# Expert rows written to one of four arrays by the rank of the choice, summed on chip, in place of an accumulating scatter

## The diff under test

- `y_acc` is replaced by `x1_rows` (the residual rows) and `y_k`, four arrays of 640 rows. Choice k of a token (its rank among the token's four) is written to row `640 * k + token`, by an indirect DMA without an add. The rank is a new bf16 column of the small table that each expert's one-hot matmul picks its rows from (6 columns become 8), and one DVE instruction makes the row number.
- The rows of the last expert, which still go through `back`, get zeros in `y_k`: GpSimd clears a buffer and scatters it.
- After that scatter has landed, four arrays of 512 rows and the 512 rows of x1 are loaded (2 MB each) into weight buffers that have come free; DVE adds tiles 2, 3 and the last addend of tile 1, GpSimd tile 0 and the rest of tile 1. The 8 sample rows are summed in a 128 x 64 layout and copied back to rows.
- The final pass takes the tiles in the order 4, 2, 0, 3, 1, after all of DVE's sums. All of the last expert's PSUM results are scaled on ScalarE (before, half of them on DVE).
- Some buffers change place, and some semaphores are merged.

```diff
+PICK = 8
+YROWS = NTILE * P
+Y_LAST = (NTILE * TOPE - 1) * P + NS - 1
+FIN_ORDER = (4, 2, 0, 3, 1)
...
-        y_acc = dram("y_acc", (NQ + CAP, D))
+        x1_rows = dram("x1_rows", (NQ + CAP, D))
+        y_k = dram("y_k", (TOPE * YROWS, D))
...
-        yf = [part(W6, slot(2) + D * t, D) if t < 4 else part(W6, slot(3), D) for t in range(NTILE)]
-        junk = part(W6, slot(3) + D, D)
+        x1_all = part(X1, 0, 4, D)
+        yf = [part(X1, D * t, D) if t < 4 else part(WR, 0, D) for t in range(NTILE)]
+        yk = [part(W7, 0, 4, D) if k == 1 else part(W6, slot((2, 0, 3, 4)[k]), 4, D) for k in range(TOPE)]
+        ys = part(XR, 512, TOPE + 1, 64)
+        junk = part(W6, slot(5), D)
...
+            sp.wait_ge(S["hTe_ready"], NE)
+            for k in range(TOPE):
+                sp.dma_start(ys[:, k, :], y_k[YROWS * k + 4 * P:YROWS * k + 4 * P + NS].rearrange("r (c x) -> (r c) x", x=64)).then_inc(S["ys_in"], 16)
+            sp.dma_start(ys[:, TOPE, :], x1_rows[4 * P:NQ].rearrange("r (c x) -> (r c) x", x=64)).then_inc(S["ys_in"], 16)
+
+            def rank_rows(k):
+                return y_k[YROWS * k:YROWS * k + 4 * P].rearrange("(t p) x -> p t x", p=P)
+
+            sp.dma_start(yk[0], rank_rows(0)).then_inc(S["y0_in"], 16)
+            sp.dma_start(x1_all, x1_rows[0:4 * P].rearrange("(t p) x -> p t x", p=P)).then_inc(S["y0_in"], 16)
+            for k in (1, 2):
+                sp.wait_ge(S["gu_free"], (NE - 1) * 3 + k)
+                sp.dma_start(yk[k], rank_rows(k)).then_inc(yk_full[k - 1], 16)
+            sp.wait_ge(S["gu_free"], NE * 3)
+            for half in (1, 0):
+                sp.dma_start(yk[3][:, 2 * half:2 * half + 2, :], rank_rows(3)[:, 2 * half:2 * half + 2, :]).then_inc(y3_full[half], 16)
+            sp.wait_ge(S["ys_step"], TOPE)
+            for r in range(NS):
+                sp.dma_start(yf[4][r:r + 1].rearrange("p (c x) -> p c x", x=64), ys[16 * r:16 * r + 16, 0, :]).then_inc(S["ys_back"], 16)
+            for n, t in enumerate(FIN_ORDER):
+                sp.wait_ge(S["fin_y"], n + 1)
                     if last and u == 1:
+                        link(po, po.memset(ysc[1][0:CAP], 0.0), "po_step", n)
+                        po.wait_ge(S["idx_kept"], e + 1)
+                        po.indirect_dma_start(y_k, bass.IndirectOffsetOnAxis(ap=idx_y[1][0:CAP, :], axis=0),
+                                              ysc[1][0:CAP], None, bounds_check=Y_LAST, oob_is_err=False).then_inc(S["zeroed"], 16)
+                        po.wait_ge(S["zeroed"], 16)
+                        po.wait_ge(gath[0], (NE // 2 + 1) * 16)
                         continue
                     po.wait_ge(S["idx_kept"], b * SELS + e + 1)
                     po.wait_ge(S["y_ready"], b * NE + e + 2)
                     po.sem_inc(S["may"], 1)
-                    po.indirect_dma_start(y_acc, bass.IndirectOffsetOnAxis(ap=idx_y[u][0:CAP, :], axis=0),
-                                          ysc[u][0:CAP], None, bounds_check=NQ - 1, oob_is_err=False, compute_op=ALU.add).then_inc(scat[u], 16)
+                    po.indirect_dma_start(y_k, bass.IndirectOffsetOnAxis(ap=idx_y[u][0:CAP, :], axis=0),
+                                          ysc[u][0:CAP], None, bounds_check=Y_LAST, oob_is_err=False).then_inc(scat[u], 16)
...
             po.memset(spare, 0.0).then_inc(S["all_added"], 1)
+
+            po.wait_ge(S["y0_in"], 32)
+            for k in range(TOPE):
+                if 0 < k < 3:
+                    po.wait_ge(yk_full[k - 1], 16)
+                for t in (0, 1) if k < 3 else (0,):
+                    if k == 3:
+                        po.wait_ge(y3_full[t // 2], 16)
+                    if k:
+                        po.wait_ge(S["po_sum"], 2 * k - 1 + t)
+                    po.tensor_tensor(yf[t], yf[t], yk[k][:, t, :], ALU.add).then_inc(S["po_sum"], 1)
...
-                        act.activation(y_last[0:64, 0:512], bank(3)[0:64], ACT.Copy, scale=gate_a[u][0:64])
+                        for h in range(2):
+                            act.activation(y_last[0:64, 512 * h:512 * h + 512], bank(3)[64 * h:64 * h + 64], ACT.Copy,
+                                           scale=gate_a[u][64 * h:64 * h + 64])
                         act.wait_ge(S["down_done"], ne * 2 + 2)
-                        for j in range(2):
+                        for j in range(4):
                             ins = act.activation(y_last[64:CAP, QW * j:QW * j + QW], bank(4, QW)[GRP * j:GRP * j + GRP], ACT.Copy,
                                                  scale=gate_b[u][GRP * j:GRP * j + GRP])
-                        ins.then_inc(S["y_ready"], 1)
+                            if j == 1:
+                                ins.then_inc(S["y_ready"], 1)
+                        ins.then_inc(S["y_rest"], 1)
...
-            pe.wait_ge(S["y_rest"], 1)
-            for t in range(NTILE):
-                if t == 4:
+            pe.wait_ge(S["idx_kept"], SELS)
+            for n, t in enumerate(FIN_ORDER):
+                if n == 0:
+                    pe.matmul(GB[0][0:TROWS[t], 0, :], back[:, t, 0:TROWS[t]], y_last[:, 0:512], start=True, stop=True)
+                    pe.wait_ge(S["y_rest"], 1)
+                    mm = pe.matmul(GB[0][0:TROWS[t], 1, :], back[:, t, 0:TROWS[t]], y_last[:, 512:D], start=True, stop=True)
+                    mm.then_inc(S["gb_ready"], 1)
...
+                L(dve.scalar_tensor_tensor(out=rt_eg[:, :, 1, :], in0=rt_eq[:, :, 2, :], scalar=2.0, in1=rt_eq[:, :, 1, :],
+                                           op0=ALU.mult, op1=ALU.add))
+                L(dve.scalar_tensor_tensor(out=gx[:, :, 0:NE, 6], in0=rt_eq[:, :, 3, :], scalar=3.0, in1=rt_eg[:, :, 1, :],
+                                           op0=ALU.mult, op1=ALU.add))
...
-            def keep(u):
-                dve.tensor_copy(idx_y[u][0:CAP, :], idx_i[u][0:CAP, :]).then_inc(S["idx_kept"], 1)
+            def keep(u, rank):
+                dve.scalar_tensor_tensor(out=idx_y[u][0:CAP, :], in0=rank[0:CAP], scalar=float(YROWS), in1=idx_i[u][0:CAP, :],
+                                         op0=ALU.mult, op1=ALU.add).then_inc(S["idx_kept"], 1)
...
-                        dve.wait_ge(S["gates_set"], ne + 1)
-                        dve.wait_ge(S["wide_done"], ne + 1)
-                        dve.tensor_scalar(y_last[0:64, 512:D], bank(3)[64:P], gate_a[u][64:P], None, ALU.mult)
-                        dve.wait_ge(S["down_done"], ne * 2 + 2)
-                        for j in range(2, 4):
-                            ins = dve.tensor_scalar(y_last[64:CAP, QW * j:QW * j + QW], bank(4, QW)[GRP * j:GRP * j + GRP],
-                                                    gate_b[u][GRP * j:GRP * j + GRP], None, ALU.mult)
-                        ins.then_inc(S["y_rest"], 1)
...
-            def fin_row(t):
+            def fin_row(m):
+                t = FIN_ORDER[m]
...
+            dve.wait_ge(S["ys_in"], 16 * (TOPE + 1))
+            for k in range(TOPE):
+                if k:
+                    dve.wait_ge(S["ys_step"], k)
+                dve.tensor_tensor(ys[:, 0, :], ys[:, 0, :], ys[:, k + 1, :], ALU.add).then_inc(S["ys_step"], 1)
+            dve.wait_ge(S["y0_in"], 32)
+            for k in range(TOPE):
+                if 0 < k < 3:
+                    dve.wait_ge(yk_full[k - 1], 16)
+                for m, t in enumerate((2, 3) if k < 3 else (2, 3, 1)):
+                    if k == 3:
+                        dve.wait_ge(y3_full[t // 2], 16)
+                    if t == 1:
+                        dve.wait_ge(S["po_sum"], 6)
+                    elif k:
+                        dve.wait_ge(S["dve_sum"], 2 * k - 1 + m)
+                    dve.tensor_tensor(yf[t], yf[t], yk[k][:, t, :], ALU.add).then_inc(S["dve_sum"], 1)
+
+            for m, t in enumerate(FIN_ORDER):
                 r = TROWS[t]
-                dve.wait_ge(yf_full[t], 16)
-                dve.wait_ge(S["gb_ready"], t + 1)
+                if t == 4:
+                    dve.wait_ge(S["ys_back"], 16 * NS)
+                elif t == 0:
+                    dve.wait_ge(S["po_sum"], 7)
+                else:
+                    dve.wait_ge(S["dve_sum"], 9 if t == 1 else 5 + t)
+                dve.wait_ge(S["gb_ready"], m + 1)
                 y2 = yf[t][0:r].rearrange("p (a b) -> p a b", a=2)
-                dve.tensor_tensor(y2, GB[t % 4][0:r], y2, ALU.add).then_inc(S["fin_gb"], 1)
-                if t:
-                    fin_row(t - 1)
+                dve.tensor_tensor(y2, GB[m % 4][0:r], y2, ALU.add).then_inc(S["fin_gb"], 1)
+                if m:
+                    fin_row(m - 1)
```

More of the change, by code:

```diff
@@ L117, in build_step @@
         pt_sb = sb("pt_sb", [1, NS * NPAGE], I32)
-        choices = sb("choices", [P, NTILE * SELS * 3])
         with ExitStack() as early:
@@ L218, in hf @@
         def hf(t):
-            return part(X2, D * t, D) if t < 4 else part(VN, D, D)
-        zrow = part(VN, 2 * D, 512)
```

(108 more changed lines are left out.)

## What the kernel has to compute

```python
# h = rms_norm(attention output + residual); N = 520 rows of 1024 (512 prompt, 8 sample), 32 experts, top 4
logits = (x @ w_router) + b_router
top_v, top_e = lax.top_k(logits, TOP_EXPERTS)
gates = jax.nn.softmax(top_v, axis=-1)
...
def expert_block(args):
    xe, e = args
    gu = xe @ w_gu[e] + b_gu[e]                       # 1024 x 2048
    gate = jnp.minimum(gu[:, :D_EXPERT], SWIGLU_LIMIT)
    up = jnp.clip(gu[:, D_EXPERT:], -SWIGLU_LIMIT, SWIGLU_LIMIT)
    act = (up + 1.0) * gate * jax.nn.sigmoid(SWIGLU_ALPHA * gate)
    return act @ w_down[e] + b_down[e]                # 1024 x 1024
...
y = jnp.zeros((N + 1, D_MODEL)).at[slot_tok].add(yb * slot_gate[:, None])[:N]
# x = x + y; y_prompt, y_sample = rms_norm(x, g_final)
```

## Baseline

| | |
|---|---|
| median of 3 runs | 1596.66 us (1596.02 to 1598.54) |
| profiled execution: own time, span | 1597.36 us, 1595.5 us |
| busy share PE, DVE, ACT, POOL | 96%, 48%, 17%, 13% |
| granted TensorE clock, mean | 0.99 |
| chain that ended last | PE 63%, DMA 32%, DVE 1%, ACT 1%, POOL 1% |
| PE waiting for `w_gu` loads, experts | 25.9 us in 31 waits, longest 1.5 us |
| 572.84 to 1545.96 us (experts) | PE busy 947.42 us, DMA 405 GB/s |
| 1545.96 to 1572.40 us (last expert) | PE busy 26.43 us, DMA 207 GB/s |
| 1572.40 to 1595.50 us (final pass) | DVE busy 13.75 us, DMA 93 GB/s |

### Profiler output for the unedited kernel

One profiled execution on the slowest core, in us unless ns is written; L12 is line 12 of the kernel. 1 busy time (PEld: TensorE's weight loads), 2 busy tenths in 40 slices (PEclk: granted clock), 3 DMA queues, 4 the chain that ended last, 5 costly groups with the idle time before them and its releaser, 6 DMA issues.

```text
span 1595.5 us, 32865 instructions
## 1 busy us (share of the span) xinstructions
PE 1538.9 (96%) x13183; PEld 710.6 (45%) x13183; DVE 771.4 (48%) x2023; ACT 278.6 (17%) x553; POOL 202.9 (13%) x269
## 2 busy tenths in 40 slices
PE   9999999999999899999999999999999999999996
PEld 7677487787745333333333333333333333333332
DVE  4359638605523553445444453445344544445344
ACT  2310020006211111111211121111111121112113
POOL 3634310015100000000000000000000000000000
PEclk9999999999999799999999999999999999999998
DMA  7455755723262599999999999999999999999992
GB/s 242 156 173 182 257 168 186 251 60 120 93 289 76 199 410 410 401 400 410 411 404 401 402 409 406 403 395 410 408 398 400 406 407 403 405 401 412 406 389 109
DMA packets 70669, 505.26 MB, mean 317 GB/s; under 512 B 12530, under 2 KB 12978, under 8 KB 45387
## 3 DMA queue, kind: packets, MB, share of 16 engines
q1 hardware_dynamic: 60338, 484.79, 76.3%
q0 software_dynamic: 10272, 19.72, 5.0%
HBM read 491.08 MB, written 21.98 MB: 322 GB/s over the span
## 4 chain that ended last, share of the span: by engine, by line
PE 63%; DMA 32%; DVE 1%; issue 1%; ACT 1%; POOL 1%; SPq 0%; DVEq 0%; POOLq 0%; ACTq 0%
PE PS L1278 32%; DMA weight_ring<-w_gu 31%; PE PS L893 16%; PE PS L1202 3%; PE PS L944 2%; PE PS L1009 2%; PE PS L995 1%; PE PS L1059 1%; PE PS L958 1%; POOL weight_ring L601 1%; PE PS L1235 1%; PE PS L1104 0%; PE PS L1284 0%; DMA region_x<-xT 0%; PE PS L1126 0%
## 5 line engine op out<-in xcount | busy, mean ns | idle before, releaser
L1278 PE MATMUL PS<-weight_ring,region_experts 128*32 128x512 f32 x5376 | 599.6, 594 | 26.2 <-DMA weight_ring<-w_gu 25.9
L1278 PEld LDWEIGHTS PS<-weight_ring,region_experts 128*32 128x32 f32 x5376 | 170.2, 110 | 422.6 <-issue 365.9
L1685 DVE TENSOR_TENSOR region_experts<-PS,region_w 128x512 f32<-128x512 f32 x96 | 66.4, 692 | 485.3 <-PE PS L1278 485.3
L1284 PE MATMUL PS<-weight_ring,act_turned 128*32 128x512 f32 x2048 | 225.6, 592 | 0.0
L893 PE MATMUL PS<-region_x,region_w 128*128 128x260 f32 (+1 forms) x928 | 209.4, 385 | 1.0 <-DVE region_x L1495 1.0
L893 PEld LDWEIGHTS PS<-region_x,region_w 128*128 128x128 f32 x928 | 175.4, 190 | 32.9 <-issue 4.6
L1676 DVE STREAM_TRANSPOSE region_experts<-region_x 32x256 f32<-32x256 f32 x372 | 161.4, 434 | 4.7
L824 ACT ACTIVATE region_experts<-region_experts 128x256 f32<-128x256 f32 x96 | 40.0, 417 | 636.6 <-DVE region_experts L1687 636.6
L1284 PEld LDWEIGHTS PS<-weight_ring,act_turned 128*32 128x32 f32 x2048 | 66.7, 110 | 153.0 <-issue 153.0
L653 POOL DMA_INDIRECT y_acc<-region_x,idx_y x31 | 44.9, 1448 | 680.0 <-ACT region_x L844 658.0
L1290 PE MATMUL PS<-weight_ring,act_turned 128*32 128x256 f32 x2048 | 116.4, 379 | 0.0
(11 more groups left out here) (269 smaller groups left out, 1093.9 us busy)
## 6 DMA issues: line engine op xcount, KB each, us to landing
weight_ring<-w_gu SPq DMA_DIRECT2D x112, 2048.0 KB, 13.2
weight_ring<-w_down SPq DMA_DIRECT2D x64, 2048.0 KB, 14.8
ring_more<-w_gu SPq DMA_DIRECT2D x16, 2048.0 KB, 23.0
region_w<-w_mt SPq DMA_DIRECT2D x33, 512.0 KB, 4.3
weight_ring<-cache_kT SPq DMA_DIRECT2D x64, 256.0 KB, 4.2
weight_ring<-cache_v SPq DMA_DIRECT2D x64, 256.0 KB, 4.0
weight_ring<-w_out SPq DMA_DIRECT2D x2, 2048.0 KB, 10.1
weight_ring<-bias_strip SPq DMA_DIRECT2D x1, 2560.0 KB, 12.1
```

Of the source, the lines that this page charges most:

```text
L1278: mm = pe.matmul(bank(g)[GRP * q:GRP * q + GRP], hTe[u][:, k, GRP * g:GRP * g + GRP], weights(k // 2, u)[:, k % 2, SEG * q:SEG * q + SEG], ...
L1284: mm = pe.matmul(bank(3)[GRP * j:GRP * j + GRP], actT[:, kk, GRP * g:GRP * g + GRP], w_dn[:, kk, 512 * h:512 * h + 512], start=(kk == 0), ...
L1685: dve.tensor_tensor(gu, bank(g), b_wide, ALU.add).then_inc(S["biased"], 1)
```

## On the chip

The kernel needs nearly the same time, 0.5% more.

| | before | after |
|---|---|---|
| median of 5 executions | 1596.27 us (1595.86 to 1598.54) | 1604.0 us (1602.56 to 1606.76) |
| ratio to before | | 1.005, 95% interval 1.0037 to 1.0063 |
| profiled execution: own time, span | 1597.36, 1595.5 us | 1602.56, 1600.6 us |

The kernel became slower by 7.7 us. The profiled execution of the changed kernel is the fastest of its five, and its span is longer by 5.1 us. Four stretches of the two traces make up those 5.1 us. "Last product ready" is the moment at which ScalarE begins to scale the last 32 rows of the last expert; the final pass begins with VectorE's first add from PSUM.

The account below looks back on a forecast made before the run. The experts were taken as bound by a loop of the w_gu load on a saturated DMA and the matmuls behind it. 15 us gained there against 11 us lost at the end gave 1592.5 us, range 1582 to 1606.

Parts of the forecast that it names:

- The experts are bound by the loop of a load and the matmuls behind it, and the accumulating scatter costs DMA time: Experts: w_gu load of about 16 us and matmuls form a loop; scatter's add costs 0.5 us a turn, 15 us.
- The loads start late and take 26 us for 10.5 MB: End: five loads of 2.1 MB start near 1560 us, take 26 us at 402 GB/s, land at 1586 us.
- VectorE's last sum ends 2.5 us behind the last load: End: VectorE's last sum ends near 1588.5 us; only then does the final pass begin, 10 us later than before.
- The final pass is 1 us longer, its last tile having 128 rows: Final pass: its last tile has 128 rows to store where it had 8, about 1 us.
- The strongest way to the other side: Experts: plain scatter occupies DMA equally, 2 to 3 us return; end loses 11 us: 1605 us; slower by over 0.2%: 0.35.
- the rank instructions are off the path: Picking of rows for the experts: the extra columns and rank instructions are off the path, with no time counted.

## Review

### Why the prediction was wrong: the gain was right in kind, the end was sized too short

The forecast was 1592.5 us, 4 us faster: 15 us gained in the experts, 11 us lost at the end. Measured: 1604.0 us, 7.7 us slower. The main cause is the time between the last expert's product and the final pass, 6.1 us before and 28.6 us after. It exceeds the 21.4 us that the plain scatter gives back. Of these 22.5 us, the loads of the four arrays and x1, with eight small copies behind them, account for 14.5 (with the loads kept and the sums left out that stretch is 20.6 us), and the sums for 8.0, of which 5.7 come from splitting them between VectorE and GpSimd (with all of them on VectorE it is 22.9 us).

- **The experts are bound by the loop of a load and the matmuls behind it, and the accumulating scatter costs DMA time: right, and mis-sized.** Forecast 15 us; the wait for weights fell by 20.0 us, from 25.9 to 5.9 us. With only the add taken out of the scatter the kernel took 1576.8 us, 19 us less than before, with a wait of 5.8 us. The queue of the gathers and scatters had carried an excess of 0.9 us a turn over what plain loads pay for its bytes; the forecast gave the add 0.5 us of that, and the wait fell by 0.65 us a turn (20.0 us over 31). The page "Collectives: The Full Stack" of the Trainium skill says, in "The bandwidth ceiling: the fold count and why AG ≠ RS ≠ AR", of the collective ReduceScatter that its add in the DMA needs two source reads for each chunk, so that it runs at about half the rate of a copy. The traces of this scatter agree in direction: 61 us of engine time for 14.85 MB became 42 us for 15.15 MB. No run here shows the two reads.
- **The loads start late and take 26 us for 10.5 MB: right in the rate, 5 us short.** They were to start 12.5 us ahead of the last product and land 13.5 us behind it. They started 10.9 us ahead of it (1543.4 against 1554.3 us), because five small loads of the sample rows stand before them in the queue, 2.5 us of issuing, and the last landed 18.9 us behind it (1573.2 us). The DMA ran at about 400 GB/s from 1545.5 to 1571 us, 26 us as forecast; from the first issue to the last landing it was 29.8 us, since about 2 us at either end carry little or no data.
- **VectorE's last sum ends 2.5 us behind the last load: this is the step that failed.** The final pass began 9.7 us behind the last landing. 2.5 us is two adds at what they cost VectorE alone; the forecast has no term for the adds on GpSimd. Beside GpSimd's adds, which took 3.32 us each, VectorE's took 3.36 us; with GpSimd's share moved to VectorE all 16 took 1.22 us, the final pass began 3.9 us behind the last landing, 6.0 us earlier, and the kernel took 1596.5 us instead of 1604.0. So without the split the change came out even with the kernel before (1595.75 us), not faster. The page "SBUF — State Buffer" of the Trainium skill says, in "SBUF: two separate sides", that a VectorE instruction with two inputs in that memory and a GpSimd instruction that reads it share one pair of ports, which the one that starts first holds for its whole instruction. The traces agree: both engines show adds of 3.3 us in lockstep, and VectorE's fall to 1.2 us without the other. How long a GpSimd add of this size takes alone was not run. GpSimd's adds of 128x528 ahead of the experts took a mean of 1.09 us in one group and 1.31 us in another; scaled to 1024 columns that is an estimate of 2.1 to 2.5 us, if nothing held those up. One such add and one of VectorE's 1.2 us, one after the other, make about the 3.3 us of a turn.
- **The final pass is 1 us longer, its last tile having 128 rows: right,** 0.8 us.
- **The strongest way to the other side was the wrong one.** It was that the plain scatter might give nothing back, with 1605 us. The time came out close to that by luck, by the other term: the scatter gave more than forecast, and the end lost 22.5 us where 10 were forecast.

The rest, 3.2 us ahead of the first expert, is not settled. Two groups of matmuls took 3.7 and 3.6 us in place of 2.1 and 2.0 at a granted clock of 0.55 and 0.50 (the 1.2 GHz level, for the first nearly all of the time; before it was 1.00, the 2.4 GHz level) in the profiled execution of the changed kernel. The second of them took 3.6 us at 0.50 in the kernel that differs from before by the scatter's flag alone, too, and 2.0 us in the changed kernel with all sums on VectorE, so it comes and goes. The first, at 48 us, was slowed in all three profiles with the change in them and in neither of the two without it, so whether the change brings it on is open.

One step that the forecast put at nothing lies in this stretch as well: **the rank instructions are off the path.** In all three profiles with the change the two instructions that make the rank stand in the chain ahead of the first expert; in that of the changed kernel (start us, us, what):

```profile
529.04 0.34 DVE region_w L1667
529.40 0.88 DVE region_v L1669
```

They take 1.2 us there. In its place a wait of 1.2 us for the first gather, which is in the profile of before, is gone, so in these two profiles little of the 3.2 us is left to them.

### What to carry to other kernels

Taking work off a stage that is bound by DMA gives at most the time that the engine next to it waits in that stage, here 25.9 us; what is put at the end instead has no such ceiling and is paid for as far as it reaches past the last product, so size it as a chain: when the loads can start, how long the bytes take from the first issue to the last landing, and the adds behind the last load. Don't split elementwise adds with two inputs in SBUF between VectorE and GpSimd to save time before measuring the pair: here one engine was faster than both. Where DMA is the bound an indirect scatter without the add was worth 19 us here; a kernel that forms the sum without reading all of it back at the end, and so keeps that, was not run.

### What the runs showed of the hardware that was not expected

- An add of 128x1024 float32 takes VectorE 1.22 us, alone or beside loads at about 400 GB/s, and 3.36 us beside the same adds on GpSimd, which then take 3.32 us.
- The indirect scatter without an add also costs GpSimd less to issue: 31 of them took a mean of 934 ns after, 1448 ns before, and 937 ns with only the flag changed.
- With the sums left out, eight copies of 4 KB, issued on the sync queue behind 10.5 MB of loads from 1555.7 us on, landed at 1574.1 us, 1.3 us behind the last of the loads.
